# gMLP's spatial bias as a VectorE add in PSUM, one output row buffer, and a new order of weight loads before the second ConvFFN

**Profile.** One profiled execution on the slowest core, in us unless ns is written; L12 is line 12 of the kernel. 1 busy time (PEld: TensorE's weight loads), 2 busy tenths in 40 slices (PEclk: granted clock), 3 DMA queues, 4 the chain that ended last, 5 costly groups with the idle time before them and its releaser, 6 DMA issues.

```text
span 2891.3 us, 51400 instructions; the slowest of 8 cores (2851.1 to 2891.3 us)
## 1 busy us (share of the span) xinstructions
PE 2799.9 (97%) x17598; PEld 1473.2 (51%) x17864; DVE 1793.7 (62%) x2513; ACT 1377.8 (48%) x2441; POOL 766.6 (27%) x1163
## 2 busy tenths in 40 slices
PE   6999999999999999998999999959999999999998
PEld 3666654444444444445666666634444444444444
DVE  3655557757658568565555555537585585675764
ACT  3444444535436345353566456636363353453543
POOL 3222233324324334230000000003242232332322
PEclk9999999999999999999999999979999999999999
DMA  9555697866545545486545654484402012022011
GB/s 178 142 125 135 140 161 140 143 118 74 123 84 84 117 60 109 122 177 146 116 100 113 129 118 101 106 140 144 141 15 73 27 47 74 11 64 74 1 59 44
DMA packets 286645, 294.52 MB, mean 102 GB/s; under 512 B 174898, under 2 KB 221234, under 8 KB 284084
## 3 DMA queue, kind: packets, MB, share of 16 engines
q1 hardware_dynamic: 225012, 224.10, 30.3%
q0 software_dynamic: 61232, 66.59, 17.0%
q10 hardware_dynamic: 144, 0.52, 0.1%
HBM read 197.85 MB, written 126.35 MB: 112 GB/s over the span
## 4 chain that ended last, share of the span: by engine, by line
PE 94%; DMA 3%; issue 1%; SPq 0%; DVE 0%; ACT 0%; POOL 0%; POOLq 0%; DVEq 0%; ACTq 0%
PE ps L817 42%; PE ps L834 21%; PE ps L387 4%; PE ps L1171 4%; PE ps L1129 4%; PE ps L1144 4%; PE ps L1158 4%; PE ps L361 3%; PE ps L350 3%; PE ps L1216 3%; PE ps L1193 2%; DMA big<-big 1%; DMA big<-a_w_in 1%; PE ps L375 0%; PE ps L376 0%
## 5 line engine op out<-in xcount | busy, mean ns | idle before, releaser
L817 PE MATMUL ps<-big 128*128 128x512 bf16 x5518 | 1213.2, 379 | 7.9 <-DVE big L1499 1.9
L817 PEld LDWEIGHTS ps<-big 128*128 128x128 bf16 x5632 | 550.9, 98 | 665.9 <-issue 2.4
L956 POOL TENSOR_TENSOR big<-big 128x512 bf16<-128x512 f32 x352 | 452.4, 1285 | 645.8 <-ACT big L869 636.8
L834 PE MATMUL ps<-big 128*128 128x512 bf16 x2759 | 607.4, 379 | 3.0
L860 ACT ACTIVATE big<-ps,big 128x512 f32<-128x512 f32 x704 | 542.6, 774 | 126.2 <-PE ps L817 125.8
L913 DVE SCALAR_TENSOR_TENSOR big<-ps,big 128x510 f32<-128x510 f32 x704 | 526.9, 748 | 73.3
L910 DVE SCALAR_TENSOR_TENSOR big<-ps,big 128x511 f32<-128x511 f32 x704 | 525.3, 746 | 61.5 <-ACT big L860 11.5
L132 ACT ACTIVATE big<-big 128x1024 bf16<-128x1024 f32 x192 | 202.7, 1056 | 539.2 <-DVE big L921 255.3
L834 PEld LDWEIGHTS ps<-big 128*128 128x128 bf16 x2816 | 275.5, 98 | 332.3
L140 POOL TENSOR_SCALAR big<-big 128x1 f32<-128x1 f32 x192 | 65.4, 341 | 1397.1 <-ACT big L132 1394.6
L921 DVE TENSOR_TENSOR big<-ps,big 128x1024 f32<-128x1024 f32 x64 | 78.4, 1225 | 450.4 <-PE ps L834 326.1
(11 more groups left out here) (88 smaller groups left out, 1893.7 us busy)
## 6 DMA issues: line engine op xcount, KB each, us to landing
hmid<-big SPq DMA_DIRECT2D x96, 512.0 KB, 3.0
big<-hmid SPq DMA_DIRECT2D x64, 512.0 KB, 4.5
big<-hin SPq DMA_DIRECT2D x32, 512.0 KB, 5.9
xf<-big SPq DMA_DIRECT2D x64, 256.0 KB, 2.7
big<-hmid SPq DMA_DIRECT2D x16, 1024.0 KB, 7.2
hout<-big SPq DMA_DIRECT2D x32, 512.0 KB, 2.9
big<-f_w_in POOLq DMA_DIRECT2D x22, 512.0 KB, 9.5
win<-f_w_in POOLq DMA_DIRECT2D x22, 512.0 KB, 9.0
```

The lines of the kernel that those rows point to most:

```text
L817: ins = e.matmul(c.bank(b + half), lhsT=W[:, k, c0:c0 + 128], rhs=self.hnT[t % 2][:, k, :], start=(k == 0), stop=(k == 7))
L834: ins = e.matmul(c.bank(u + half), lhsT=self.gated[:, k, b * 128:(b + 1) * 128], rhs=self.Wd[:, k, half * 512:(half + 1) * 512], start=(k ...
L956: e.tensor_tensor(out=self.gated[:, j, :], in0=self.accG[n % 3], in1=self.accU[n % 3], op=ALU.mult).then_inc(self.s_prod, 1)
```

**Timings so far.**

| | us |
|---|---|
| median of 3 runs | 3016.72 (2868.18 to 3367.69) |
| the profiled execution, its own time | 2892.81 |
| its span on the slowest core (core 4) | 2891.3 |
| spans of the 8 cores | 2851.1 to 2891.3 |

**Task.**

```python
def gmlp_mixer(h, w_in, v_norm_g, w_s, b_s, w_out):      # D = 1024, block 128, 8 groups of 128
    z = gelu(h @ w_in)
    u, v = split(z, 2, axis=-1)
    v = rmsnorm(v, v_norm_g)
    w = where(mask[None], w_s, 0)
    s = einsum('gij,bnjgc->bnigc', w, v) + b_s.T[None, None, :, :, None]
    return (u * s.reshape(B, S, 1024)) @ w_out

# layer 0: h += gmlp_mixer(rmsnorm(h));            h += conv_ffn(rmsnorm(h))
# layer 1: h += chunk_attention(rmsnorm(h), k, v); h += conv_ffn(rmsnorm(h)); final rmsnorm
# conv_ffn: a = h @ w_in (1024 x 5632); causal width-3 depthwise conv + bias; silu(gate) * up; @ w_down
```

**Change tried.** In phase A the bias matmul and the preparation of its operands go. The bias is loaded as f32 into all 128 partitions, and VectorE adds it to the result in PSUM before the product. The spatial weights (cast to bf16 by the load), the v gain and the bias are loaded on GpSimd's queue between the fourth and the fifth part of Wv, and SyncE asks for input rows 6 and 7 after Wo has landed. The normalised output rows have one buffer instead of two. At the end of phase B, GpSimd asks for F1's first weight groups once the transposes of the last tile but one have landed, and for groups 9 and 10 once those of the last tile have. SyncE asks for F1's second input transpose after F1's down weights have landed.

```diff
 def pe_S(self, e, n):
-            e.wait_ge(self.s_bs, 6)
...
-            e.matmul(out, lhsT=vn[:, g * 128:(g + 1) * 128], rhs=self.wsT[:, g, :], start=True, stop=False)
-            ins = e.matmul(out, lhsT=c.ones128, rhs=self.bs128[:, g, :], start=False, stop=True)
+            ins = e.matmul(out, lhsT=vn[:, g * 128:(g + 1) * 128], rhs=self.wsT[:, g, :], start=True, stop=True)
 def dve_begin(self, e):
-        self.dve_spatial(e)
 def dve_prod(self, e, n):
+        if n == 0:
+            e.wait_ge(self.s_b, 16)
+        S = self.core.ps[:, b * 512: b * 512 + 1024].rearrange("p (a b) -> p a b", a=8, b=128)
         e.wait_ge(self.s_S, n + 1)
+        e.tensor_tensor(out=S, in0=S, in1=self.bs, op=ALU.add).then_inc(self.s_biased, 1)
...
+        e.wait_ge(self.s_biased, n + 1)
+        e.tensor_tensor(out=self.prod[n % 2], in0=S, in1=self.u_rows(i)[:, :, s * 128:(s + 1) * 128],
+                        op=ALU.mult).then_inc(self.s_prod, 1)
 def dve_xo(self, e, n):
-        if n >= 2:
-            e.wait_ge(self.s_xost[n % 2], 16 * (n // 2))
-        self.onorm.dve_apply(e, n, self.xo[n % 2], self.hin[self.x_slot(n)], self.gf).then_inc(self.s_xo, 1)
+        if n >= 1:
+            e.wait_ge(self.s_xost, 16 * n)
+        self.onorm.dve_apply(e, n, self.xo, self.hin[self.x_slot(n)], self.gf).then_inc(self.s_xo, 1)
 def pool_begin(self, e):
-        e.memset(self.btmp, 0.0).then_inc(self.s_bz, 1)
...
         for k in range(8):
             e.dma_start(out=self.Wv[:, k, :], in_=w["a_w_in"][k * 128:(k + 1) * 128, 1024:2048]).then_inc(self.s_wv[k], 16)
+            if k == 3:
+                e.dma_start(out=self.gv, in_=w["a_v_norm_g"].partition_broadcast(128)).then_inc(self.s_gv, 16)
+                e.dma_start(out=self.wsb, in_=w["a_w_s"].rearrange("g i j -> i g j")).then_inc(self.s_wsb, 16)
+                e.dma_start(out=self.bs.rearrange("p a b -> p (a b)"), in_=w["a_b_s"].partition_broadcast(128)).then_inc(
+                    self.s_b, 16)
 def sp_begin(self, e):
-        e.wait_ge(c.s_win[6], 16)
-        e.dma_start(out=self.wsf, in_=w["a_w_s"].rearrange("g i j -> i g j")).then_inc(self.s_ws, 16)
-        e.dma_start(out=self.gv, in_=w["a_v_norm_g"].partition_broadcast(128)).then_inc(self.s_gv, 16)
-        e.wait_ge(self.s_bz, 1)
-        e.dma_start(out=self.btmp[0:1, :], in_=w["a_b_s"][0:1, :]).then_inc(self.s_b, 16)
-        e.dma_start(out=self.btmp[32:33, :], in_=w["a_b_s"][0:1, :]).then_inc(self.s_b, 16)
-        e.wait_ge(self.s_wv[3], 16)
+        e.wait_ge(self.s_wo, 64)
         self.sp_load(e, 6)
         self.sp_load(e, 7)
 def pool(self, e):
         e.wait_ge(self.s_pre_f, 16 * 33)
+        e.wait_ge(b.s_OT[0], 32 * 8)
         e.wait_ge(b.s_pV, 64)
         self.pool_win1(e, 0)
...
+            if j == 3:
+                e.wait_ge(b.s_OT[1], 32 * 8)
+                self.pool_win1(e, 9)
+                self.pool_win1(e, 10)
             if j == 6:
                 e.wait_ge(b.s_wo, 64)
                 self.pool_win1(e, 6)
                 self.pool_win1(e, 7)
-                self.pool_win1(e, 9)
-                self.pool_win1(e, 10)
 def sp(self, e):
         b.wait_h_stored(e, 31)
-        f1.sp_T(e, 1)
         for t in range(8):
...
             f1.sp_hr(e, 4 * t)
             f1.sp_hr(e, 4 * t + 1)
+            if t == 0:
+                e.wait_ge(f1.s_wd, 32)
+                f1.sp_T(e, 1)
```

More of the change, by code:

```diff
@@ L37, in __init__ @@
         self.ident = self.small([128], BF16)
-        self.ones128 = self.small([128], BF16)
         self.neghalf = self.small([2], F32)
@@ L176, in __init__ @@
         self.prod = [c.at(198656 + 2048 * a, [8, 128], BF16) for a in range(2)]
-        self.xo = [c.at(202752, [1024], BF16), c.at(206848, [1024], BF16)]
-        self.bs128 = c.at(204800, [8, 128], BF16)
-        self.wsf = c.at(49152, [8, 128], F32)
+        self.xo = c.at(202752, [1024], BF16)
+        self.bs = c.at(204800, [8, 128], F32)
         self.wsb = c.at(53248, [8, 128], BF16)
         self.identf = c.at(55296, [128], F32)
-        self.btmp = c.at(57344, [1024], F32)
-        self.bhi = c.at(61440, [1024], BF16)
-        self.blo = c.at(63488, [1024], BF16)
         self.norm = RowNorm(c, "ain")
@@ L192, in __init__ @@
         self.s_wo = c.sem("a_wo_in")
-        self.s_ws = c.sem("a_ws_in")
         self.s_wsb = c.sem("a_wsb")
@@ L196, in __init__ @@
         self.s_wsT = c.sem("a_wsT")
-        self.s_bz = c.sem("a_bias_zero")
         self.s_b = c.sem("a_bias_in")
-        self.s_bs = c.sem("a_bias_step")
+        self.s_biased = c.sem("a_S_biased")
         self.s_in = c.sems("a_in", 8)
         self.s_hst = c.sems("a_h_stored", 8)
-        self.s_xost = c.sems("a_xo_stored", 2)
+        self.s_xost = c.sem("a_xo_stored")
         self.s_xn = c.sem("a_xn")
@@ L336, in pe_wsT @@
         b = c.pe_take_unit(e, "wsT", ("wsT", self.s_wsT), 1)
-        e.wait_ge(self.s_wsb, 1)
+        e.wait_ge(self.s_wsb, 16)
         for g in range(8):
@@ L525, in dve_tile @@
         self.dve_res(e, 2 * i + 1)
[L527 to L543, removed]
     def dve_wsT(self, e):
@@ L572, in dve_prod @@
             e.wait_ge(self.s_O, n - 1)
-        e.tensor_tensor(out=self.prod[n % 2], in0=self.core.ps[:, b * 512: b * 512 + 1024].rearrange(
-            "p (a b) -> p a b", a=8, b=128), in1=self.u_rows(i)[:, :, s * 128:(s + 1) * 128],
-            op=ALU.mult).then_inc(self.s_prod, 1)
+        e.wait_ge(self.s_biased, n + 1)
+        e.tensor_tensor(out=self.prod[n % 2], in0=S, in1=self.u_rows(i)[:, :, s * 128:(s + 1) * 128],
+                        op=ALU.mult).then_inc(self.s_prod, 1)
     def dve_res(self, e, n):
@@ L721, in sp_store_x @@
         e.wait_ge(self.s_xo, n + 1)
-        e.dma_start(out=self.xf_d[n * 128:(n + 1) * 128, :], in_=self.xo[n % 2]).then_inc(self.s_xost[n % 2], 16)
+        e.dma_start(out=self.xf_d[n * 128:(n + 1) * 128, :], in_=self.xo).then_inc(self.s_xost, 16)
     def wait_h_stored(self, e, n):
@@ L731, in wait_x_stored @@
     def wait_x_stored(self, e, n):
[L732 to L735, removed]
+        e.wait_ge(self.s_xost, 16 * (n + 1))
 class PhaseF:
@@ L2033 @@
 INPUTS = [("a_norm_g", [1024]), ("a_w_in", [1024, 2048]), ("a_v_norm_g", [1024]), ("a_w_s", [8, 128, 128]),
-          ("a_b_s", [1, 1024]), ("a_w_out", [1024, 1024]),
+          ("a_b_s", [1024]), ("a_w_out", [1024, 1024]),
           ("f_norm_g0", [1024]), ("f_cw0", [128, 176]), ("f_w_in0", [1024, 2 * DFF]), ("f_w_down0", [DFF, 1024]),
@@ L2075, in host_layout @@
     W["a_w_s"] = f(inputs["a_w_s"][0])
-    W["a_b_s"] = f(np.asarray(inputs["a_b_s"][0]).reshape(1, 1024))
+    W["a_b_s"] = f(np.asarray(inputs["a_b_s"][0]).reshape(1024))
     W["a_w_out"] = f(inputs["a_w_out"][0])
```

**Estimate beforehand.** TensorE, busy 97% of the span, was taken to bound the kernel. The sum 2891 - 33 - 14 + 4 + 6 gave 2854 us, and 2847 for cores without the long wait; the forecast was 2848, between 2828 and 2880.

**Effect.** Faster: a run takes 0.69% less time than it did.

| | before | after |
|---|---|---|
| median of the first runs, us | 2942.45 (4 runs) | 2888.85 (2854.25 to 3220.45, 4 runs) |
| ratio of the times | | 0.9931, 95% interval 0.9903 to 0.9958 |
| profiled execution, its own time | 2892.81 | 2854.59 |
| spans of the cores in it | 2851.1 to 2891.3 | 2842.9 to 2853.0 |

The kernel is 0.7% faster: a small gain, clear of the noise and within 2%. In some executions of either kernel the cores of one die run at a lower clock and take longer; two of these four runs of the changed kernel are of that kind (2923.10 and 3220.45 us), the ratio leaves them out, and the other two took 2854.25 and 2854.59 us.

What follows compares the result with a forecast made beforehand.

Steps and rivals of the forecast that it cites:

- nearly all of this goes, and all cores then stand near 2855: End of attention: holding the next phase's weights removes nearly all the 33.3 us transpose wait; every core ends near 2855 us.
- 4 us allowed for a new wait at the last tile's transposes: End of attention: loads start some 10 us later and meet the last tile's transposes, a new, smaller wait of 4 us.
- two waits of 30 us each, named as the strongest way to lose: TensorE waits 30 us each for first ConvFFN weights and last tile's transpose, start costs 20 us more: 2925 us.
- 256 matmuls are worth 14 us: gMLP phase: 8 bias matmuls are worth 0.45 us, 32 steps 14 us, off the end since TensorE has no gaps.
- 32 adds on VectorE, so I count nothing: gMLP phase: adds of 1.22 us, 39 us in all, cost nothing; VectorE idles over a third of the phase.
- nor for the single row buffer: its store lands between two uses: gMLP phase: one buffer for normalised output rows costs nothing, because its store lands between two uses.
- 6 us for the start: Start: three constants between two halves of Wv, and rows 6 and 7 after Wo, cost 6 us.
- the likeliest time is 2848 us, between 2828 and 2880: Whole kernel: 2848 us expected; chance 0.12 of over 2% faster, 0.84 within 2%, 0.04 of over 2% slower.

**Why the prediction was right about the main wait and missed in size.**

**The main cause.** The kernel became 0.7% faster because TensorE no longer waits for the DMA transposes of the last tile but one at the end of attention. With nothing but the hold on the next phase's weights the kernel before ran at 0.9929 of its time (0.9885 to 0.9973), and with nothing but the gMLP part at 0.9984 (0.9960 to 1.0008). Before, the weights were asked for 1.7 us ahead of the transposes, which then took 37.5 us to land on core 4; with the hold, attention took 597 to 598 us on every core, against 597 to 634. The metric is the slowest of 8 cores, so a wait that is 33 us on one core and nothing on another costs the most that any core has. The gMLP part adds little: the whole change took 2854.25 and 2854.59 us, the hold alone 2857.03 to 2859.77.

**Step "nearly all of this goes, and all cores then stand near 2855": it held.** With the hold alone the slowest core ended at 2855.5 to 2858.2 us. The wait was counted at 33 us and attention gave 35.8 on the slowest core, since TensorE's granted clock fell to 0.50 in the wait and was 1.00 again only some 5 us behind its end, an estimated 2.3 us more. The 4 us allowed for a new wait at the last tile's transposes were not needed: there was none, and for F1's weights TensorE waited 0.6 us at most. So the two waits of 30 us each, named as the strongest way to lose, did not come in the traced execution of the changed kernel; with the hold alone, one execution of 3408.25 us had waits of 17.0 to 36.8 us for F1's weights on five cores.

**Step "256 matmuls are worth 14 us": it held.** With them left out and nothing in their place, the first ConvFFN began 13.2 us earlier in the median of the cores, and the shortest way from the first spatial step to it fell by 12.5 us. The Trainium skill, page "VectorE: DVE Perf Modes", section "The TRN2 errata — SBUF-src ops pay a fixed extra latency per instruction", gives a matmul of N columns 6 + N cycles at 2.4 GHz, and 60 at the least. The trace agrees: 16 matmuls of 128 columns took 0.90 us, 56 ns each, and 134 cycles are 56 ns.

**Step "32 adds on VectorE, so I count nothing": it failed, by 2 to 3 us.** In the steady tiles it is true: they come every 22.71 us where it was 23.61, the full saving. But the first tiles and the last two spatial steps have too few matmuls between a spatial step and its user. TensorE waited 1.3 and 0.4 us for the product in the first tiles, and the first ConvFFN kept about 0.9 us that no other cause was found for.

**Step "nor for the single row buffer: its store lands between two uses": it failed, by 1 to 3 us.** It was judged by the steady tiles. At the end of the phase the store of row 30 took 9.9 us to land on core 6, VectorE stood 4.4 to 6.0 us for it and TensorE then 1.9 to 3.5 us. With a buffer of its own for the last row the first ConvFFN went from 933.4 to 935.6 us down to 932.3 on all cores.

**Step "6 us for the start": it held in size, and its reason was half the story.** The first spatial step came at 64.9 to 72.6 us instead of 59.7 to 66.9, 5.7 us later at the latest core and 3.3 in the median. But it is not the place of the constants that costs. Asked for later, they made the first spatial step 7 us earlier and the first ConvFFN only 1 us; with rows 6 and 7 early too, TensorE waited for the spatial weights instead. Moving loads moves the wait. The bias now fills 128 partitions, 512 KB against 8 KB, which at the 178 GB/s of the first 72 us before is an estimate of 2.9 us of transfer; that this is the cost was not tried by itself.

**Step "the likeliest time is 2848 us, between 2828 and 2880": it failed, and by it the outcome lies outside the range.** The prediction added up 2854 us for the core with the long wait and 2847 for the others. The metric is the slowest core, so its own sum said 2854, and nothing in it leads to 2848. And the range gave nothing, without a reason, to executions that take longer than such a sum, though two of the three times before were 3016.72 and 3367.69 us. Two of the four times of the changed kernel were 2923.10 and 3220.45, so their median came out at 2888.85. What made these two long was not tried. Against the other two, 2854.25 and 2854.59, the forecast is 6 us low.

**The sum, term by term.** That the added-up 2854 meets the 2853.0 us of the slowest core is in part luck: the 4 us for a wait that did not come and 3 us too little for the old one stand against 5 us for the adds and the row buffer, which were put at nothing. The last column compares the slowest core after with the slowest before; the matmuls and the adds are parted by the run without bias matmuls, and the row buffer by the run with a buffer of its own.

| term, us | in the sum | measured |
|---|---|---|
| wait for the transposes | -33 | -35.8 |
| bias matmuls | -14 | -13.0 |
| new wait at the last tile | +4 | 0 |
| start | +6 | +5.7 |
| adds on VectorE | 0 | +2.0 |
| single row buffer | 0 | +2.8 |
| from 2891 to | 2854 | 2853.0 |

The gain was also read too large, 43 us from the profiled execution, since the one profiled execution before (2892.81 us) had a long wait; eleven other runs before took 2865 to 2902 us with a median of 2878.

**What stays open** is why the same order of requests cost core 4 33 us and core 7 nothing. On core 7 the loads were asked for 1.7 us ahead of the transposes too, and these landed after 14.3 us, just in time. The Trainium skill, page "DMA: Bandwidth & Descriptors", section "Queues, rings and completion order", says that each DMA engine takes turns between the queues it has work for, a packet at a time. By that rule transposes beside loads are slowed, and the trace agrees that far: the slower of the two took 14.3 to 37.5 us by core beside the loads, and 5.4 to 7.7 with the loads held back. But on core 4 the loads were slow as well, 35.9 us in the median against 8.8 on core 7. Core 4's DMA engines were busy from 1915 to 1930 us and moved only 48 to 62 GB/s, where core 7's moved 196 to 414 from 1895 to 1920. Turns between a core's own queues do not tell what slowed all of core 4's traffic, and no run was made for it.

**What to carry to other kernels.**

When bulk loads for the next phase and a small transfer that the current phase waits for are asked for at nearly the same time, let the bulk wait for the small one, as long as the next phase still has its first weights in time; one such wait, put on GpSimd's queue, was worth the whole gain here. Look at such a wait on all cores and in several executions before pricing it, because the slowest core is the metric and a few us saved on all cores show only when no core has such a wait. Check a shared buffer or an added VectorE step at the first and last tiles of a phase too, since those have the least work to hide behind.

**What the runs showed of the hardware that was not expected.**

- A pair of DMA transposes of an SBUF tile, the slower of which lands in 5.4 to 7.7 us by core with the weight loads held back, took 14.3 us on one core and 37.5 us on another in the same execution when 3 MB of loads had been asked for 1.7 us before it, and on the latter the queue that issued them was held for 24.9 us.
- A store of 256 KB that lands in 2.3 us in the median of the gMLP phase took 9.9 us where the next phase's weights were coming in.
- At the start the order of the loads hardly counts: three orders of the same loads put the start of the first ConvFFN within 1.6 us of each other, though the first spatial step moved by 7 us.
- A wait costs more than its idle time: in 33.3 us without work TensorE's granted clock fell to 0.50 (1.2 GHz) and was 1.00 again only some 5 us after the work came back, and matmuls of 379 ns took up to 631 in between.
